# Encoder layer with expert routing: GpSimd's order around the LayerNorm, gather slots, the queue of converted weights, and the router search's update

**Profile.** How to read it: one execution, slowest core, us unless ns; L and a number is a source line. 1 busy time by engine, 2 the same in 40 slices (tenths; PEclk the granted TensorE clock), 3 DMA queues, 4 the chain that set the end, 5 groups by cost and what they waited for, 6 DMA issues and landing times.

```text
span 2000.9 us, 26299 instructions; the slowest of 8 cores (1954.0 to 2000.9 us)
## 1 busy us (share of the span) xinstructions
PE 1671.3 (84%) x8730; PEld 789.1 (39%) x8730; DVE 787.8 (39%) x1146; ACT 603.3 (30%) x904; POOL 738.9 (37%) x672
## 2 busy tenths in 40 slices
PE   4965999968665999834589999979799897959997
PEld 2433444434332444421244444434344343423333
DVE  4527344444253444456712222212122121226776
ACT  4103223344013333311632222212122121216665
POOL 4366311023466011025033636536355353412332
PEclk9976799979886999955789999989899898979999
DMA  9667979672989999879028999999999999854553
GB/s 236 103 115 105 129 121 184 140 226 74 113 110 124 128 163 155 203 219 345 9 65 231 259 263 286 293 263 279 260 285 277 272 281 278 214 135 146 187 193 120
DMA packets 204067, 379.61 MB, mean 190 GB/s; under 512 B 30592, under 2 KB 111872, under 8 KB 203392
## 3 DMA queue, kind: packets, MB, share of 16 engines
q1 hardware_dynamic: 108000, 272.41, 43.1%
q0 software_dynamic: 95936, 105.53, 37.7%
HBM read 352.60 MB, written 120.59 MB: 236 GB/s over the span
## 4 chain that ended last, share of the span: by engine, by line
PE 49%; DMA 25%; DVE 7%; POOL 7%; issue 7%; ACT 3%; SPq 1%; POOLq 0%; DVEq 0%; ACTq 0%
PE ps L670 14%; PE ps L1012 6%; PE ps L985 6%; PE ps L963 5%; PE ps L968 5%; DMA we<-w 5%; DMA stage<-w_exp_down 4%; DMA stage<-w_exp_up 4%; PE ps L813 4%; DMA acc_scr<-xtC 3%; PE ps L792 2%; POOL we L415 2%; DMA stage<-w_exp_gate 2%; DMA V<-v_scr 2%; DMA xg<-h_scr,idxT 2%
## 5 line engine op out<-in xcount | busy, mean ns | idle before, releaser
L670 PE MATMUL ps<-hT,WA 128*128 128x512 bf16 x1792 | 439.6, 402 | 36.6 <-ACT upad L1058 18.1
L415 POOL CAST we<-stage 128x2048 bf16<-128x2048 f32 x120 | 235.0, 1968 | 171.7 <-DMA stage<-w_exp_up 91.8
L670 PEld LDWEIGHTS ps<-hT,WA 128*128 128x128 bf16 x1792 | 180.1, 102 | 260.5 <-issue 111.9
L963 PE MATMUL ps<-xgT,we 128*128 128x512 bf16 x1024 | 246.6, 384 | 25.1 <-DMA we<-w 23.0
L968 PE MATMUL ps<-xgT,we 128*128 128x512 bf16 x1024 | 242.2, 379 | 0.0
L1568 DVE TENSOR_TENSOR hidT<-ps,sge 128x512 bf16<-128x512 f32 x128 | 88.5, 692 | 383.9 <-PE ps L968 368.7
L985 PE MATMUL ps<-we,hidT 128*128 128x512 bf16 x1024 | 232.2, 383 | 4.8 <-DVE hidT L1568 4.6
L610 POOL DMA_INDIRECT acc_scr<-ye,idxT x64 | 101.0, 1579 | 266.0 <-DVE ye L1575 245.1
L1187 ACT ACTIVATE sge<-ps 128x512 f32<-128x512 f32 x128 | 76.4, 597 | 388.5 <-PE ps L963 385.6
L963 PEld LDWEIGHTS ps<-xgT,we 128*128 128x128 bf16 x1024 | 100.6, 99 | 150.2 <-issue 33.1
L432 POOL TENSOR_SCALAR st<-st 128x1 f32<-128x1 f32 x64 | 16.6, 260 | 378.8 <-ACT h2t L1068 325.9
(11 more groups left out here) (196 smaller groups left out, 2053.4 us busy)
## 6 DMA issues: line engine op xcount, KB each, us to landing
stage<-w_exp_gate SPq DMA_DIRECT2D x40, 1024.0 KB, 21.6
stage<-w_exp_up SPq DMA_DIRECT2D x40, 1024.0 KB, 15.0
stage<-w_exp_down SPq DMA_DIRECT2D x40, 1024.0 KB, 13.0
we<-w SPq DMA_DIRECT2D x18, 2048.0 KB, 31.4
xtA<-x SPq DMA_DIRECT2D x32, 512.0 KB, 9.6
xtC<-x SPq DMA_DIRECT2D x32, 512.0 KB, 12.1
acc_scr<-xtC SPq DMA_DIRECT2D x32, 512.0 KB, 7.7
x<-acc_scr SPq DMA_DIRECT2D x32, 512.0 KB, 3.4
```

What stands on the lines that cost most here:

```text
L415: e.tensor_copy(out=WE[ex % 2][c // 4][:, 2 * (c % 4):2 * (c % 4) + 2, :], in_=stage[ch % NST][:]).then_inc(sem["wc"], 1)
L670: r = e.matmul(psf(bank), lhsT=WA[:, j, k, :], rhs=hT[:, k, b * 512:(b + 1) * 512], start=(k == 0), stop=(k == 7))
L963: r = e.matmul(psf(2 + f % 2), lhsT=Wg[:, k, f * 128:(f + 1) * 128], rhs=xgT[sl][:, k, :], start=(k == 0), stop=(k == 7))
```

**Timings so far.**

| what | value |
|---|---|
| time, median of 3 runs | 2020.78 us (2019.8 to 2199.36) |
| the profiled execution's own time | 2002.49 us |
| its span on core 2, the slowest | 2000.9 us |
| spans of the eight cores | 1954.0 to 2000.9 us |
| busy: PE, DVE, POOL, ACT | 84%, 39%, 37%, 30% |
| chain that ended last | PE 49%, DMA 25%, DVE 7%, POOL 7%, issue 7%, ACT 3% |
| HBM read and written | 352.60 MB, 120.59 MB |

**Computes.**

```python
h = rms_norm(x, norm1_g)
z = h @ w_in                                   # 3584 columns: glu_a, glu_b, pool_in, 2 x 1024 gates
gates = sigmoid(z[..., c3:] + b_gate)
v = a * sigmoid(b)                             # conformer conv module, 512 channels
v = depthwise_conv(v, 31 taps) + conv_b
y_conv = silu(layer_norm(v, ln_g, ln_b)) @ w_conv_out
y_pool = multiscale_pool(u, w_pool, scale)     # windows 2/4/8/16, one for each group of 128 channels
x = x + (gates[..., :D] * y_conv + gates[..., D:] * y_pool) @ w_out
# experts choose tokens: each takes its 256 best tokens of each sequence
h = rms_norm(x, norm2_g)
aff = softmax(h @ w_router)
top_val, top_idx = top_k(aff.T, 256)
xg = h[top_idx]
hid = silu(xg @ w_gate[e]) * (xg @ w_up[e])
x = x + scatter_add((hid @ w_down[e]) * top_val, top_idx)
# gated per-layer embedding, then the last norm
g = sigmoid(rms_norm(x, norm3_g) @ w_pg + b_pg)
x = x + g * rms_norm(p @ w_ple, ple_norm_g)
out = rms_norm(x, final_g)
```

**Patch.**

1. GpSimd, in the mixing: the pooling block (3, 0) and the two powers of the LayerNorm come before the wait for the last V2 load and before the issue of the conversion copies, of W_out (first sequence) and of the copy of p (second sequence).
2. TensorE and ScalarE, in the mixing: in block b = 0 the gate products alternate between two pairs of PSUM banks (2, 3 and 4, 5). The pair j = 1 runs ahead of the LayerNorm transposes, j = 2 and j = 3 between and after them, and the later ones run one or two rounds ahead of their branch products. The gate products have their own semaphore, "gp".
3. Gathered rows have three slots, and GpSimd gathers for expert ex + 2 where it gathered for ex + 1.
4. The three loads of a converted expert are issued by ScalarE on its own queue at the start of the expert before; SyncE's queue carries only the staged chunks.
5. Router search, 23 of the 32 counts: the candidate's update took `steps` as a scalar from SBUF. Now lowT = candT - step/2 is made while the count is being summed, and the update is a product with the step and a plain addition.

```diff
-    xg = [em.take("xg%d" % sl, [128, 4, HW], F32) for sl in range(2)]
+    xg = [em.take("xg%d" % sl, [128, 4, HW], F32) for sl in range(3)]
...
         for ex in range(NE):
             if ex in CONV:
-                for c12 in range(NST):
-                    load_w(ex + 1, c12)
-                if ex == CONV[0]:
-                    e.wait_ge(sem["wcv"], 32 * 3 * len(CONV))
-                for m in range(3):
-                    e.wait_ge(sem["eu" if m < 2 else "dn"], 8 * (ex - 1))
-                    e.dma_start(out=WE[ex % 2][m][:], in_=W16[m][nconv(ex), :, :].rearrange("(k p) f -> p k f", p=128)).then_inc(sem["wb%d" % m], 16)
                 continue
-            for c12 in range(NST if ex - 1 in CONV else 0, 12):
+            for c12 in range(12):
                 load_w(ex, c12)
...
             if s == 0:
-                for i in range(4):
+                for i in range(3):
...
-                    else:
-                        e.dma_start(out=Wout[:].rearrange("p k c -> p (k c)"), in_=w_out).then_inc(sem["wol"], 16)
-                        for pos in range(3):
-                            convert(pos)
...
             else:
-                for i in range(4):
+                for i in range(3):
                     e.wait_ge(sem["v2"], 16 * (4 + i + 1))
                     convert(7 + i)
...
-                e.dma_start(out=PTS, in_=p_in, max_dma_last_dim=2048).then_inc(sem["ptc"], 16)
-                for pos in range(11, 13):
-                    convert(pos)
             pool_block(s, 3, 0)
             for h in range(2):
...
                 e.tensor_tensor(out=lrs[:, ln], in0=lrs[:, ln], in1=mhalf[:, 0:8], op=ALU.pow).then_inc(sem["lnr"], 1)
+            e.wait_ge(sem["v2"], 16 * (4 * s + 4))
+            if s == 0:
+                e.dma_start(out=Wout[:].rearrange("p k c -> p (k c)"), in_=w_out).then_inc(sem["wol"], 16)
+                for pos in range(3):
+                    convert(pos)
+            else:
+                e.dma_start(out=PTS, in_=p_in, max_dma_last_dim=2048).then_inc(sem["ptc"], 16)
+                for pos in range(10, 13):
+                    convert(pos)
...
         def gather(ex):
-            sl = ex % 2
-            if ex >= 2:
-                e.wait_ge(sem["trg"], 4 * (ex - 1))
+            sl = ex % 3
+            if ex >= 3:
+                e.wait_ge(sem["trg"], 4 * (ex - 2))
...
         gather(0)
         gather(1)
+        gather(2)
...
-            if ex >= 1 and ex + 1 < NE:
-                gather(ex + 1)
+            if ex >= 1 and ex + 2 < NE:
+                gather(ex + 2)
...
# TensorE, gate_products(b, j)
-                if J % 32 >= 1:
-                    e.wait_ge(sem["gsa"], 2 * J - 1)
-                mm8(2, 12 + j, b).then_inc(sem["gc"], 1)
-                if J % 32 >= 1:
-                    e.wait_ge(sem["gsa"], 2 * J)
-                mm8(3, 20 + j, b).then_inc(sem["gc"], 1)
+                bank = 4 if b == 0 and j % 2 == 1 else 2
+                back = 2 if b == 0 else 1
+                if J % 32 >= back:
+                    e.wait_ge(sem["gsa"], 2 * (J - back) + 1)
+                mm8(bank, 12 + j, b).then_inc(sem["gp"], 1)
+                if J % 32 >= back:
+                    e.wait_ge(sem["gsa"], 2 * (J - back) + 2)
+                mm8(bank + 1, 20 + j, b).then_inc(sem["gp"], 1)
...
             gate_products(0, 0)
+            gate_products(0, 1)
             for g in range(4):
...
+                if g % 2 == 1:
+                    gate_products(0, 2 + g // 2)
...
                 for j in range(8):
-                    if b + j > 0:
+                    if b >= 1:
                         gate_products(b, j)
                     branch_products(b, j)
+                    if b == 0 and 1 <= j < 5:
+                        gate_products(0, j + 3)
...
# ScalarE, experts
+        def load_converted(ex):
+            if ex == CONV[0]:
+                e.wait_ge(sem["wcv"], 32 * 3 * len(CONV))
+            for m in range(3):
+                e.wait_ge(sem["eu" if m < 2 else "dn"], 8 * (ex - 1))
+                e.dma_start(out=WE[ex % 2][m][:], in_=W16[m][nconv(ex), :, :].rearrange("(k p) f -> p k f", p=128)).then_inc(sem["wb%d" % m], 16)
...
         for ex in range(NE):
+            if ex + 1 in CONV:
+                load_converted(ex + 1)
...
# VectorE, router search
         for bit in range(1, 24):
-            count(ALU.is_ge)
-            rstep(e.tensor_scalar(out=tmpT[:], in0=total, scalar1=CAP - 0.5, scalar2=0.5 if bit < 23 else 1.0, op0=ALU.is_ge, op1=ALU.subtract))
-            rstep(e.scalar_tensor_tensor(out=candT[:], in0=tmpT[:], scalar=steps[:, bit - 1:bit], in1=candT[:], op0=ALU.mult, op1=ALU.add))
+            begin_count(ALU.is_ge)
+            step_col = steps[:, bit - 1:bit]
+            rstep(e.scalar_tensor_tensor(out=lowT[:], in0=step_col, scalar=-0.5 if bit < 23 else -1.0, in1=candT[:], op0=ALU.mult, op1=ALU.add))
+            end_count()
+            rstep(e.scalar_tensor_tensor(out=tmpT[:], in0=total, scalar=CAP - 0.5, in1=step_col, op0=ALU.is_ge, op1=ALU.mult))
+            rstep(e.tensor_tensor(out=candT[:], in0=tmpT[:], in1=lowT[:], op=ALU.add))
```

More of the change, by code:

```diff
@@ L51 @@
                "xc0", "xc1", "xc2", "xc3", "x1s0", "x1s1", "x1s2", "x1s3", "h2s0", "h2s1"]
-            + ["wl%d" % i for i in range(NST)] + ["wcv", "wb0", "wb1", "wb2"] + ["xg0", "xg1", "sc0", "sc1", "sc2", "sc3", "wf"]
+            + ["wl%d" % i for i in range(NST)] + ["wcv", "wb0", "wb1", "wb2"] + ["xg0", "xg1", "xg2", "sc0", "sc1", "sc2", "sc3", "wf"]
             + ["%s%d" % (n, i) for n in ("fo",) for i in range(NF)] + ["gn", "ptc", "ept", "epw", "pg", "bp", "rtb", "rtq", "rtl", "hx"])
@@ L203, in gate_value @@
     def gate_value(ex, q):
-        return xg[ex % 2][:, q, HD + ex:HD + ex + 1]
+        return xg[ex % 3][:, q, HD + ex:HD + ex + 1]
     rm = Bump(nc, base, xg_at, 206 * K)
@@ L235, in build @@
     sameq = rm.take("sameq", [128, 128], F32)
-    candT, baseT, tmpT, cntT, needT = [rm.take(n, [128, 1], F32) for n in ("candT", "baseT", "tmpT", "cntT", "needT")]
+    candT, baseT, tmpT, cntT, needT, lowT = [rm.take(n, [128, 1], F32) for n in ("candT", "baseT", "tmpT", "cntT", "needT", "lowT")]
     pTall = at(88, "pTall", [128, 32 * 256], BF16)
@@ L524, in pool_program @@
                         load_gates(2 * i + 1)
-                    elif i == 2:
+                    else:
                         e.dma_start(out=Wco[:].rearrange("p k c -> p (k c)"), in_=w_co).then_inc(sem["wrest"], 16)
                         e.dma_start(out=Wpool[:].rearrange("p g c -> p (g c)"), in_=w_pool).then_inc(sem["wrest"], 16)
-                    else:
-                        e.dma_start(out=Wout[:].rearrange("p k c -> p (k c)"), in_=w_out).then_inc(sem["wol"], 16)
-                        for pos in range(3):
-                            convert(pos)
                     if 1 <= i < 3:
@@ L931, in transposes_x @@
         def transposes_x(ex, kp):
-            sl = ex % 2
+            sl = ex % 3
             if kp == 0:
-                e.wait_ge(sem["xg%d" % sl], 16 * 4 * (ex // 2 + 1))
+                e.wait_ge(sem["xg%d" % sl], 16 * 4 * (ex // 3 + 1))
             n = 4 * ex + kp
@@ L1032, in tile_a @@
             if n == 16:
-                e.wait_ge(sem["gc"], 128)
+                e.wait_ge(sem["gc"], 64)
             e.activation(out=hb[:, n % NHB, :], in_=XT[n % NXT][:], func=AF.Square, accum_out=col(c)).then_inc(sem["ssq"], 1)
@@ L1038, in evac_a @@
             if B >= 4:
-                e.wait_ge(sem["gc"], 32 * (B - 3))
+                e.wait_ge(sem["gp"], 16 * (B - 3))
             e.activation(out=hT[:, 0:2, (B % 4) * 512:(B % 4 + 1) * 512], in_=psb(0).rearrange("p (j t) -> p j t", j=2),
@@ L1108, in act_program, with gates @@
                     evac_u(s, i, b)
+            def gates(b, j):
+                J = 8 * (4 * s + b) + j
+                if J % 32 >= 2:
+                    e.wait_ge(sem["mg"], J - 1)
+                bank = 4 if b == 0 and j % 2 == 1 else 2
+                e.wait_ge(sem["gp"], 2 * J + 1)
+                e.activation(out=sgc[j % 2][:], in_=psf(bank), func=AF.Sigmoid, bias=cw(C_BG + j)).then_inc(sem["gsa"], 1)
+                e.wait_ge(sem["gp"], 2 * J + 2)
+                e.activation(out=sgp[j % 2][:], in_=psf(bank + 1), func=AF.Sigmoid, bias=cw(C_BG + 8 + j)).then_inc(sem["gsa"], 1)
             e.wait_ge(sem["su"], 16)
+            e.wait_ge(sem["xn"], 16 * s + 4)
+            gates(0, 0)
+            gates(0, 1)
             for g in range(4):
@@ L1118, in act_program @@
                 for j in range(8):
[L1119 to L1125, removed]
+                    if b > 0 or j >= 2:
+                        gates(b, j)
                     m = 4 * (b - 1) + j // 2
@@ L1405, in merge @@
                 J = 8 * (4 * s + b) + j
-                e.wait_ge(sem["gc"], 4 * J + 3)
+                e.wait_ge(sem["gc"], 2 * J + 1)
                 e.wait_ge(sem["gsa"], 2 * J + 1)
@@ L1409, in merge @@
```

(8 more changed lines are left out.)

**Effect.** The kernel now needs 5.9% more time.

The changed kernel took 2141.8 us against 2020.3 us before, a ratio of 1.059 with a 95% interval of 1.049 to 1.070. The forecast was 1991 us.

The account below looks back on a forecast made before the run. No single engine was taken to bound the four places touched; DMA engines were seen as full in the second sequence and experts. Gains of 8 + 10 + 0 + 12 = 30 us off 2020.8 gave 1991 us, range 1963 to 2020.

Parts of the forecast that it names:

- a second queue that isn't behind four staged chunks: Expert stage: converted loads on their own queue address TensorE's 23.0 us wait for converted weights; no separate size given.
- a gain within 12 us for the experts: Expert stage: 12 us kept for earlier gathers and the second queue together, out of 46 us of waits.
- the slow side: Whole kernel: the forecast's slower end, range up to 2020 us; slower by over 2% had chance 0.04.
- TensorE's 46 us of waits in the experts: Expert stage: 23.4 us for gathered rows and 23.0 us for converted weights; most would return as waits for staged chunks.
- The mixings' 18 us: Both mixing sequences: 8 us kept in the first, 10 of 21 us in the second, its DMA engines being full.
- the copies are only moved: Second mixing sequence: conversion copies are only moved, given as the reason to keep 10 of its 21 us.
- the strongest way to a slower kernel: Experts gain nothing as casts come later, and delayed conversion copies hold up second-sequence stores: about 2025 us; no separate chance.
- The early gate products' 16 us: Mixings: three more gate pairs fill TensorE's gaps around LayerNorm transposes, 8 us in each sequence before the cuts.
- The router search's 0 us: Router search: the new update still reads two SBUF tensors, so the loop stays locked to GpSimd's casts: 0 us.

**Why the prediction was wrong.**

The main cause of the slowdown is that ScalarE issues the weights of the six converted experts (those whose weights were copied to HBM in bfloat16 beforehand). Each comes in three loads of 2 MB, issued at the start of the expert before. The first two are issued in about 1.4 us. The issue of the third lasts up to 32 us, and meanwhile ScalarE does no activation: stops of 27, 32, 6, 26, 30 and 33 us in the slowest core. TensorE has two PSUM banks ahead for its gate products and then stands too, 112.8 us in all, and its granted clock was at the lower level (0.50) when it went on after the first stop. That the third load waits for room in the queue is the reading: issued 28 us later it took 0.37 us at four of six places in one core. What makes the room no run shows. With this part alone added to the kernel before, the time grew by 4.5% and the expert stage from 760 to 851 us; with it undone in the changed kernel the stage fell from 850 to 785 us; and with only the third load moved behind the eight activations it fell to 784 us. A second cause is GpSimd's new order in the mixings (29 us), and a third is the earlier gathers, which cost 0.9% of the time once the other two are put back.

The steps of the prediction, one by one:

- The converted loads on ScalarE's queue, "a second queue that isn't behind four staged chunks" (the 1 MB pieces of float32 weights that GpSimd casts), were counted as a gain within 12 us for the experts. This step failed, and it is the main one: I priced what the queue does with the data and put the issue's cost to its engine at nothing. The experts took 90 us more. The trace of the kernel before had the cost: the same three loads took SyncE's queue 18.8 to 26.8 us to issue at the six places in core 2, on an engine that computes nothing. Had I asked who stands for these in ScalarE, the sum would have had six times 20 to 25 us on the slow side. The Trainium skill, in "DMA: Bandwidth & Descriptors", section "Issuing engines are not separate DMA queues", says that starting DMAs from several engines saves only the sequencer's time of issue, which is usually small beside the DMA. The trace agrees with the first half: on either queue the stage lasted 784 or 785 us. It doesn't agree with "small" here: an issue of 27.66 us for three loads that took 40.2 us (median of one) from issue to landing.
- That, with the DMA engines full, most of TensorE's 46 us of waits in the experts would come back as waits for staged chunks, and 12 us be gained: right in that they come back, short in size, and they came back as waits for converted weights. With ScalarE out of the way (the converted loads back on SyncE), the gathers one expert earlier took TensorE's wait for gathered rows from 21.6 to 0 us in one core and raised the wait for converted weights from 18.7 to 58.6 us. With GpSimd's order and the queue put back, the kernel took 1.008 times the time before with three gather slots and 0.999 times with two; the experts took 780 and 756 us, on two chips. The wait went to the converted experts 7 and 12, each behind two direct ones: in core 2, from the start of expert 6 to that of expert 7 it took 59.2 us, of which the last 1.3 us were this wait, and with three slots 70.9 us, of which 27.0 us were. (Other experts got shorter; that core's whole stage grew by only 6 us, the median of the cores by 25 us.) Why the new wait is longer than the old one was not settled. In that core the DMA share falls from 1.0 to 0.88 and 0.82 in the stretches of an expert each behind the two long waits, where the kernel before had no such stretch under 0.94 between 1066 and 1686 us; so some DMA time is lost there. Whether that is the whole of it was not tried.
- The mixings' 18 us, mostly from GpSimd making the LayerNorm's powers before it issues its copies: that mechanism was right for the wait itself. The second LayerNorm's power came 0.9 us after the statistics instead of 13.4 us. What failed was "the copies are only moved", a term put at nothing. Issued 20 to 25 us later, the conversion copies left the DMA engines idle (share 0.00 from 166 to 187 us), were in part still under way when GpSimd came to the next one, and stopped it for 38.7 and 42.7 us in the middle of the norms' powers, against 16.7 and 18.2 us before. The router search, which follows the mixings, started at 890 us instead of 861; with the old order it started at 860 us. So the order is shown to be the cause; that it acts through the idle DMA engines and these stops is read from the trace. I had named the delayed copies as the strongest way to a slower kernel, but at 2025 us, and with the expert stage merely gaining nothing.
- The early gate products' 16 us: not seen. With the old order and the gate products still early the search started at 860 us, as before the change. Why this gain vanishes was not tried; that the DMA engines are full behind it is a guess.
- The router search's 0 us: right. The update without a scalar from SBUF still reads two tensors from SBUF and still ends with GpSimd's cast (1.48 us long beside one); alone it takes 0.16 us, and the old update took 0.22 us. Search and index took 158 us, before 156 us. The Trainium skill, in "GPSIMD Engine Reference", section "Specifications", says that GpSimd's SBUF interfaces are shared with VectorE and contended by instructions with two SBUF inputs; by that rule the addition waits as the old update did, and the trace agrees.

**What to carry to other kernels.**

A load is not free for the engine that issues it: read how long the issue takes on the queue it has now, and ask what stands behind it on the queue it is to get. On an engine that computes, put a large load behind the work that others wait for, or let an engine with nothing to compute issue it. Where the DMA engines are the pace, the issue of their work comes before a wait that is only for latency, and a wait taken away upstream can return at the next transfer, in one core here larger than it was (58.6 us against 21.6 and 18.7 us).

**What the runs showed of the hardware.**

ScalarE's queue took two loads of 2 MB (rows of 2 KB) in about 1.4 us, and the third only later: ScalarE stood for 26 to 33 us at five of the six places of the changed kernel, with a DMA share of 1.00 or 1.01, and for 6 us at one. Issued 28 us after the first two, the third took 0.37 us at four of six places. On SyncE's queue, behind four loads of staged chunks, the three took 18.8 to 26.8 us; there the second load, too, took 11 to 20 us at five of the six places.

GpSimd's queue took six halves of conversion copies in 6 us. At six later places of the two kernels the issue of a half waited 7 to 43 us, until the half issued just before it had landed (0.4 to 0.5 us after); elsewhere the halves went out without such a wait. What decides between the two cases was not tried.

A plain 128x1 addition on VectorE with two SBUF inputs waited up to the end of a cast on GpSimd, in 16 of 16 cases, and a scalar from SBUF made no difference to that (19 of 19 of the old updates beside a cast).
